# Three expert weight buffers in turn, and overflow blocks one iteration later, in a two-layer mixture-of-experts block

## The edit

Blocks are listed in one order, 0, 1, then for each x of seven: experts 2x+2 and 2x+3, extra block x. Block n takes weight buffer n mod 3, so `mix` holds expert 2 first, read before the loop once `yb3` is done, and the extra blocks all lie in buffer 1. TensorE and ScalarE follow one pattern for all blocks: gate-up of n, with the transpose of n-1 inside it, token rows where the next blocks need them, down of n-1. SyncE issues the down weights of a block behind the gate and up weights of the next. GpSimd issues the next pair of token rows once the pair before is transposed, then stores blocks up to the one that the pair stands behind. `tok` and `xsq` move out of the third buffer's place.

```diff
-BLOCKS = [(i, b) for i in range(TURNS) for b in range(3) if b < 2 or i < XB]
+BUFFERS = 3
+BLOCKS = [(e, False) for e in range(2)]
+for x in range(XB):
+    BLOCKS += [(2 * x + 2, False), (2 * x + 3, False), (x, True)]
...
+PAIRS = ["xp0"]
+PAIR_BEHIND = {}
+for n in range(NB):
+    if n + 2 < NB and BLOCKS[n + 2][1] and pair_of(n + 2) not in PAIRS:
+        PAIR_BEHIND[n] = pair_of(n + 2)
+    elif n + 1 < NB and not BLOCKS[n][1] and BLOCKS[n][0] % 2 and BLOCKS[n][0] + 1 < NE:
+        PAIR_BEHIND[n] = f"xp{BLOCKS[n][0] + 1}"
+    if n in PAIR_BEHIND:
+        PAIRS.append(PAIR_BEHIND[n])
...
-        tok = view(mix, 2048, TT, D)
+        tok = view(mix, 3 * SLOT, TT, D)
...
-        xsq = view(mix, 0, KT, T)
+        xsq = view(mix, 3 * SLOT + TT * D, KT, T)
...
+        def expert_weights(n):
+
+            b = n % BUFFERS
             return xw if b == 2 else ring[:, 3 * SLOT * b:3 * SLOT * (b + 1)]
...
+                for n, j in ((1, 1), (1, 2), (0, 0), (0, 1), (2, 0), (2, 1), (2, 2), (0, 2), (1, 0)):
+                    if n == 2:
+                        if j == 0:
+                            sp.wait_ge(DV.sem, DV.at("yb3", l))
+                    else:
+                        sp.wait_ge(PE.sem, PE.at(LAST_USE_OF_SLOT[3 * n + j], l))
+                    load(n, (j,))
+                held = None
+                for n in range(BUFFERS, NB):
...
+                    load(n, (0, 1), which)
+                    if held:
+                        load(*held)
+                    held = (n, (2,), which)
+                load(*held)
...
-                    gate_up(e0, range(KT))
-                    gate_up(e1, range(0, 6))
-                    hidden_rows(e0)
-                    gate_up(e1, range(6, KT))
-                    if x is not None:
-                        if i % 2 == 0:
-                            token_rows(i, 2)
-                        down(e0)
-                        gate_up(x, range(0, 6))
-                        hidden_rows(e1)
-                        gate_up(x, range(6, KT))
-                        down(e1)
-                        hidden_rows(x)
-                        token_rows(i + 1, 0)
-                        down(x)
...
+                token_rows("xp0")
+                for n in range(NB):
+                    gate_up(n, range(0, 6))
+                    if n:
+                        hidden_rows(n - 1)
+                    gate_up(n, range(6, KT))
+                    if n in PAIR_BEHIND:
+                        token_rows(PAIR_BEHIND[n])
+                    if n:
+                        down(n - 1)
+                hidden_rows(NB - 1)
+                down(NB - 1)
...
+                pair_rows("xp0")
+                done = 0
+                for r, name in enumerate(PAIRS[1:]):
+                    behind = [n for n in PAIR_BEHIND if PAIR_BEHIND[n] == name][0]
+                    pool.wait_ge(MP.sem, MP.at(PAIRS[r], l))
+                    pair_rows(name)
+                    while done < behind:
+                        store(done)
+                        done += 1
+                while done < NB:
+                    store(done)
+                    done += 1
```

More of the change, by code:

```diff
@@ L316, in dve_steps, with pair_of @@
     return s
-TURNS = NE // 2
-BLOCKS = [(i, b) for i in range(TURNS) for b in range(3) if b < 2 or i < XB]
+BUFFERS = 3
+BLOCKS = [(e, False) for e in range(2)]
+for x in range(XB):
+    BLOCKS += [(2 * x + 2, False), (2 * x + 3, False), (x, True)]
 NB = len(BLOCKS)
-NUMBER = {ib: n for n, ib in enumerate(BLOCKS)}
+LOADS = [len(range(i, NB, BUFFERS)) for i in range(BUFFERS)]
+LAST_BLOCK = [i + BUFFERS * (LOADS[i] - 1) for i in range(BUFFERS)]
 STORES = [len(range(i, NB, 2)) for i in range(2)]
-RAW = [(i, b) for i in range(TURNS) for b in (0, 2) if b == 0 or (i % 2 == 0 and i < XB)]
-def moe_steps():
[L330 to L335, removed]
-        if x is not None:
[L337 to L344, removed]
+def pair_of(n):
+    i, extra = BLOCKS[n]
+    return ("xx" if extra else "xp") + str(i - i % 2)
+PAIRS = ["xp0"]
[7 more added lines that the diff above has]
+        PAIRS.append(PAIR_BEHIND[n])
+def moe_steps():
+    pe, act = ["xp0"], ["xp0"]
+    for n in range(NB):
+        pair = [PAIR_BEHIND[n]] if n in PAIR_BEHIND else []
+        pe += [f"hT{n - 1}"] * (n > 0) + [f"gu{n}"] + pair + [f"d{n - 1}"] * (n > 0)
+        act += [f"hT{n - 1}"] * (n > 0) + [f"sg{n}"] + pair + [f"out{n - 1}"] * (n > 0)
+    pe += [f"hT{NB - 1}", f"d{NB - 1}"]
+    act += [f"hT{NB - 1}", f"out{NB - 1}"]
+    return pe + four("yT"), act + ["y0", "y1"], [f"h{n}" for n in range(NB)] + ["y0", "y1"]
 MOE_PE, MOE_ACT, MOE_DVE = moe_steps()
@@ L542, in part_lo @@
             return view(split_w, 2 * PART * (j % PARTS) + PART, KT, P)
-        def expert_weights(b):
+        def expert_weights(n):
+            b = n % BUFFERS
             return xw if b == 2 else ring[:, 3 * SLOT * b:3 * SLOT * (b + 1)]
@@ L569, in program @@
         ring_full = [sem(f"ring_full{i}") for i in range(SLOTS)]
-        expert_full = [sem(f"expert_slot{i}_full") for i in range(SLOTS)]
-        extra_full = [sem(f"extra_expert_{n}_full") for n in ("gate", "up", "down")]
+        expert_full = [[sem(f"expert_{n}_{b}_full") for n in ("gate", "up", "down")] for b in range(BUFFERS)]
         cleared = sem("token_rows_cleared")
@@ L674, in _ @@
                                 sp.wait_ge(ys_full[t], l * 32)
-                        nb = NUMBER[TURNS - 1, u // 3]
+                        nb = LAST_BLOCK[u // 3]
                         if l:
@@ L685, in _, with load @@
                 matrices = ("w_gate", "w_up", "w_down")
[L687 to L702, removed]
+                def load(n, parts, which=None):
+                    i, is_extra = BLOCKS[n]
+                    for j in parts:
+                        to = expert_weights(n)[:, SLOT * j:SLOT * j + SLOT]
+                        m = w[matrices[j]][l:l + 1, bass.ds(which[0], 1) if is_extra else slice(i, i + 1)]
+                        m = m.rearrange("a b p n -> p (a b n)")
+                        if n >= BUFFERS:
+                            old = n - BUFFERS
+                            sp.wait_ge(MP.sem, MP.at(f"d{old}" if j == 2 else f"gu{old}", l))
+                        full = expert_full[n % BUFFERS][j]
+                        if is_extra:
+                            sp.dma_start(to, m, cond=which[1]).then_inc(full, 16)
+                        else:
+                            sp.dma_start(to, m).then_inc(full, 16)
@@ new lines, in _ @@
+                for n, j in ((1, 1), (1, 2), (0, 0), (0, 1), (2, 0), (2, 1), (2, 2), (0, 2), (1, 0)):
+                    if n == 2:
+                        if j == 0:
+                            sp.wait_ge(DV.sem, DV.at("yb3", l))
+                    else:
+                        sp.wait_ge(PE.sem, PE.at(LAST_USE_OF_SLOT[3 * n + j], l))
+                    load(n, (j,))
+                held = None
+                for n in range(BUFFERS, NB):
+                    i, is_extra = BLOCKS[n]
+                    which = None
+                    if is_extra:
@@ L703, in _ @@
                         if i == 0:
                             sp.wait_ge(DV.sem, DV.at("rows of tokens", l))
-                            sp.wait_ge(scattered, l * 64 + 64)
                         e = sp.value_load(extra[0:1, i:i + 1], min_val=0, max_val=NE - 1)
                         used = sp.value_load(extra[0:1, XB + i:XB + i + 1], min_val=0, max_val=1)
[L708 to L713, removed]
+                        which = (e, used)
@@ L722, in _ @@
                             sp.wait_ge(ys_full[t], 64)
-                    nb = NUMBER[TURNS - 1, s // 3]
+                    nb = LAST_BLOCK[s // 3]
                     sp.wait_ge(MP.sem, MP.at(f"gu{nb}" if s % 3 < 2 else f"d{nb}", 1))
@@ L1074, in _, with token_rows @@
                     .then_inc(PE.sem, PE.one("counts"))
-                def token_rows(i, b):
-                    r = RAW.index((i, b))
+                def token_rows(name):
+                    r = PAIRS.index(name)
                     if r:
-                        old, was = RAW[r - 1]
-                        pe.wait_ge(MA.sem, MA.at(f"xx{old}" if was else f"xp{old}", l))
+                        pe.wait_ge(MA.sem, MA.at(PAIRS[r - 1], l))
                     else:
@@ L1084, in token_rows @@
                         pe.wait_ge(DV.sem, DV.at("rows of tokens", l))
-                    pe.wait_ge(raw_full, l * (16 * len(RAW)) + 16 * (r + 1))
+                    pe.wait_ge(raw_full, l * (16 * len(PAIRS)) + 16 * (r + 1))
                     for k in range(KT):
@@ L1088, in token_rows @@
                                            ident)
-                    name = f"xx{i}" if b else f"xp{i}"
                     ins.then_inc(MP.sem, MP.one(name))
                 def weights_full(n, j):
[L1093 to L1097, removed]
+                    b = n % BUFFERS
```

(86 more changed lines are left out.)

## The program it belongs to

```python
def first_block(...):
    for l in range(DEPTH):                      # 2 layers
        h = rmsnorm(x, norm1_g[l]) * (1.0 + sc1) + sh1
        x = x + g1 * token_mix(h, ...)
        h = rmsnorm(x, norm2_g[l]) * (1.0 + sc2) + sh2
        x = x + g2 * grouped_moe(h, w_router, router_bias, w_gate[l], w_up[l], w_down[l])
# grouped_moe: for each token t and each of its 2 chosen experts e
#   y[t] += weight[t, e] * ((silu(h[t] @ w_gate[e]) * (h[t] @ w_up[e])) @ w_down[e])
#   w_gate, w_up: 1024 x 512, w_down: 512 x 1024, all float32
```

## The kernel as it stood

| what | value |
|---|---|
| time, median of 3 | 2097.59 us (2095.94 to 2101.18) |
| profiled execution | 2101.24 us, span 2099.4 us |
| TensorE busy, over the span | 1885.4 us (90%) |
| gate-up matmuls from the ring (L1113) | 1024, mean 607 ns |
| down matmuls (L1137) | 512, mean 594 ns |
| stores of expert outputs (L1370) | 92, mean 541 ns on GpSimd |
| 404 to 688 us (expert loop, first layer) | DMA engines full but for two dips until 675 us, 111.77 MB |
| 1043 to 1304 us (expert loop, second layer) | DMA engines full until about 1291 us, 104.73 MB |

### Its profile

One profiled execution on the slowest core, in us unless ns is written; L12 is line 12 of the kernel. 1 busy time (PEld: TensorE's weight loads), 2 busy tenths in 40 slices (PEclk: granted clock), 3 DMA queues, 4 the chain that ended last, 5 costly groups with the idle time before them and its releaser, 6 DMA issues.

```text
span 2099.4 us, 26022 instructions
## 1 busy us (share of the span) xinstructions
PE 1885.4 (90%) x10456; PEld 1309.5 (62%) x10456; DVE 582.5 (28%) x1087; ACT 534.3 (25%) x923; POOL 81.1 (4%) x137
## 2 busy tenths in 40 slices
PE   4799998588999599999499998599979999987998
PEld 1467767333333467768333333477779997677998
DVE  1134142200000235141200000323155542235554
ACT  1001231111111200231111111315045442444543
POOL 0000000010110100000011111000000000000000
PEclk8899999699999799999699999699989999998999
DMA  9976443699998756452699996677954553222450
GB/s 390 427 312 249 182 185 130 260 424 396 416 417 344 291 191 248 185 198 116 245 424 415 421 416 276 270 311 293 367 207 165 196 205 125 90 121 110 170 200 20
DMA packets 54478, 546.30 MB, mean 260 GB/s; under 512 B 7280, under 2 KB 11632, under 8 KB 23408
## 3 DMA queue, kind: packets, MB, share of 16 engines
q1 hardware_dynamic: 42656, 505.66, 59.9%
q0 software_dynamic: 11728, 39.33, 4.9%
HBM read 590.58 MB, written 27.79 MB: 295 GB/s over the span
## 4 chain that ended last, share of the span: by engine, by line
PE 83%; DMA 7%; DVE 4%; issue 2%; DVEq 1%; ACT 1%; POOL 1%; SPq 0%; POOLq 0%; ACTq 0%; PEldq 0%
PE bank L836 26%; PE bank L1113 14%; PE bank L1137 7%; PE bank L801 6%; PE bank L802 6%; PE bank L803 6%; PE bank L846 4%; DMA ring<-in_w_up 3%; DMA ring<-in_ada 3%; PE bank L1247 2%; PE bank L950 1%; PE bank L907 1%; PE bank L1316 1%; PE bank L1230 1%; PE bank L1087 1%
## 5 line engine op out<-in xcount | busy, mean ns | idle before, releaser
L836 PE MATMUL bank<-h_t,ring 128*128 128x256 f32 (+1 forms) x1824 | 409.5, 386 | 27.3 <-DVE h_t L1930 24.0
L836 PEld LDWEIGHTS bank<-h_t,ring 128*128 128x128 f32 (+1 forms) x1824 | 348.4, 192 | 84.5 <-issue 22.9
L801 PE MATMUL bank<-split_x,split_w 128*128 128x256 f32 x1024 | 289.3, 283 | 1.1 <-DVE split_w L2198 1.1
L802 PE MATMUL bank<-split_x,split_w 128*128 128x256 f32 x1024 | 288.9, 282 | 0.0
L803 PE MATMUL bank<-split_x,split_w 128*128 128x256 f32 x1024 | 288.7, 282 | 0.0
L1113 PE MATMUL bank<-ring,h_t 128*64 128x512 f32 x1024 | 233.3, 607 | 13.5 <-DMA ring<-in_w_up 9.8
L801 PEld LDWEIGHTS bank<-split_x,split_w 128*128 128x128 f32 x1024 | 194.9, 190 | 2.9 <-DVE split_w L2198 2.9
L802 PEld LDWEIGHTS bank<-split_x,split_w 128*128 128x128 f32 x1024 | 194.9, 190 | 0.0
L803 PEld LDWEIGHTS bank<-split_x,split_w 128*128 128x128 f32 x1024 | 194.8, 190 | 0.0
L2198 DVE TENSOR_TENSOR split_w<-ring,split_w 128x1024 fp32r<-128x1024 f32 x128 | 156.3, 1225 | 92.0 <-ACT split_w L1642 91.7
L1113 PEld LDWEIGHTS bank<-ring,h_t 128*64 128x64 f32 x1024 | 84.0, 140 | 147.7 <-issue 145.9
(11 more groups left out here) (306 smaller groups left out, 1795.0 us busy)
## 6 DMA issues: line engine op xcount, KB each, us to landing
ring<-in_ada SPq DMA_DIRECT2D x48, 2048.0 KB, 13.8
ring<-in_w_gate SPq DMA_DIRECT2D x32, 2048.0 KB, 12.7
ring<-in_w_up SPq DMA_DIRECT2D x32, 2048.0 KB, 17.6
ring<-in_w_down SPq DMA_DIRECT2D x32, 2048.0 KB, 15.2
ring<-in_mlp_w SPq DMA_DIRECT2D x32, 2048.0 KB, 8.7
ring<-in_w_in SPq DMA_DIRECT2D x16, 2048.0 KB, 8.7
mix<-in_w_gate SPq DMA_DIRECT2D x14, 2048.0 KB
mix<-in_w_up SPq DMA_DIRECT2D x14, 2048.0 KB
```

The lines of the kernel that those rows point to most:

```text
L801: pe.matmul(out, hi, x_hi, start=start, stop=False, **kw)
L802: pe.matmul(out, hi, x_lo, start=False, stop=False, **kw)
L836: ins = pe.matmul(bank[0:width, place * T:place * T + T], w_ap[:, k, c0:c0 + width], rhs[:, k, :], start=(k == 0), stop=(k == nk - 1))
```

## Timing with the edit

Slower: a run takes 2.5% more time than it did.

The changed kernel takes 2152.99 us (median of 4, 2146.91 to 2154.54); the kernel before, beside it, 2098.52 us. The ratio is 1.0252, 95% interval 1.0235 to 1.0269: slower by 54 us. The profiled execution has a span of 2150.4 us.

A forecast was written before the change was run, and what follows sets the result against it. It took TensorE's chain as binding the second layer nearly throughout, with waits for weights added in the first. Eight stops of 7 us, less 18, gave +38; at 6.5 us a stop it took +34: 2131 us, range 2092 to 2152.

The forecast's parts named there:

- How long TensorE stands: At four adjacent pairs a layer, token rows land 18.3 us after the transposes, wanted after 11: TensorE stands 7 us each.
- A less crowded DMA: At each stop, token rows read over less crowded DMA engines could take about 2 us off.
- The slow matmuls behind a stop: On TensorE after each stop, a lower granted clock could add 2 us.
- The term of 6.5: The cost taken for each of eight TensorE stops, 6.5 us instead of 7, giving +34 us in all.
- The gain in the first layer: Three experts read before the loop, 6.3 MB less wanted early: the first layer falls to the second's length, 18 us less.
- The rival: Token-row reads in the expert loops land in about 4 us, no stop arises, time 2080 us; chance of faster 0.13.
- The prediction's list of pairs: In the new order, token-row pairs are transposed behind blocks 1, 2, 3, 6, 8, 9, 12, 14, 15; adjacent at 2, 3, 9, 15.
- the old code left at least 14 us: In the kernel before, where the new order has its stops, token-row reads had at least 14 us.

## Looking back

### Why the prediction was right

The main cause of the 54 us is the order of two issues on GpSimd's queue. Token rows reach TensorE two blocks (a pair) at a time, through one buffer that is free again once the pair is transposed. At four places in each layer two pairs follow in adjacent blocks. The changed kernel issues the second pair's read only after storing a block whose down product stands behind the first pair's transposes. Issuing that read ahead of the store, and nothing else, brought 2153.0 us down to 2100.8, within 0.2% of the kernel before. The prediction had named this order and these places as the cause; it forecast 2131 us, 2092 to 2152.

**How long TensorE stands.** The forecast was a read issued 5.3 us after the transposes, landing 13 us later and wanted after 11: 7 us at four places a layer. At the first of these places the transposes ended at 424.10 us, the read was issued at 429.70, 5.6 us later, and landed 13.9 us after that: 19.5 us behind the transposes, where TensorE wanted it after 11.0. The waits of TensorE (called stops here) were 8.5, 7.2, 8.2 and 7.5 us in the first layer and 8.2, 7.2, 3.4 and 3.6 in the second, at just those places, 53.6 us in all. The kernel before left such a read more room: one issued at 422.68 us, ahead of the store, was wanted at 436.99, 14.3 us later, and landed in time.

**A less crowded DMA.** Faster reads were allowed for, about 2 us a stop, the author's estimate; reads took 3.6 to 14.1 us before, and in the first layer one issued at 510.09 us, with the DMA engines 0.46 busy, landed after 4.1. The changed kernel has faster reads too: five with the engines 0.76 to 0.95 busy from issue to landing took 8.4 to 10.2 us, but TensorE waited for none of them. Among the eight reads behind the stops, faster ones came only at the last two of the second layer, which landed in 8.7 and 8.8 us, against 12.5 to 13.9 at the other six. The DMA engines were 1.01 and 0.99 busy there too, so an idler DMA is not what the trace shows at these two; why these two were faster is open.

**The slow matmuls behind a stop.** Each stop was taken at 6.5 us, the 2 us for the clock set off against faster reads. The trace of the kernel before shows such a loss: behind its stop of 8.06 us 24 gate-up matmuls were 2.9 us longer, at a granted clock of 0.65 from 498.35 to 506.53 us, and behind one of 4.56 us, at 465.80, they took 7.07 us, 1.8 longer, at 0.76. The term of 6.5 was too small. Against a loop of 264.3 us without a wait for weights or token rows (the second loop of the kernel before), the first layer's 304.1 us leave 8.4 us beyond the waits, and the second's 293.4 leave 6.9: about 1.9 us a stop on average. Read one by one, the transposes and the down product directly behind a stop were 1.7 to 2.4 us longer, and behind the 3.4 us stop not at all. A stop cost 6.7 in waiting and 1.9 in clock, 8.6 in all. Eight of them make 69 us; less the 18 us that was subtracted for the first layer, that is +51, where +34 was forecast. Had the 2 us for the clock been added with nothing set against it, the sum would have been 8 x 9, less 18, +54, but that would have been luck, since the 18 us did not come from where the forecast took them (told below). The median came out 1 us above the upper end of the stated range, 2152. The granted clock at the stop near 535 us was 0.82 during it and 0.67 in the 6 us after, with 1.97 us for transposes that take 1.09 otherwise, and 1.00 from 549 us. Behind the 3.4 us stop the trace showed no drop: the granted clock was 1.00 and the transposes took 1.09.

**The gain in the first layer.** This is the step that failed. The forecast took 18 us off for reading a third expert during routing. The sum needed the first layer's waits for weights (14.4 us before) to vanish, and they did, but not for that reason. With the stops removed by a second token-row buffer, 10.7 us of waits for weights were there again and the first loop took 279.5 us, 2.8 less than before, while the second took 266.7, 2.4 more. So without the stops the change moves nothing: 2099.7 us. Counted this way, taking the stops away brings back 52 us, just the 8 x 6.5 of the forecast, and the miss (+54 against +34) is nearly all in the 18 us. The stops themselves had given the DMA engines the time to catch up. That reading 6.3 MB early brings the first loop down to the second's length failed in two ways. With all three buffers full the DMA engines idled at the loop's start (0.66 busy over 30 us, against 1.01 before), which by estimate lost about 10 of the 15 us that 6.3 MB take at 420 GB/s; with the early read undone the loops grew by 5.6 and 5.7 us, which fits. And what binds the first layer is its amount of reading: with the extra experts' weights not read at all, the loops took 264.5 and 264.9 us and the kernel 2084.2.

**The rival.** That reads of token rows would land in about 4 us was wrong. Only the first two reads of a layer, issued while the weights queue was quiet, took 3.6 to 3.8 us (the DMA engines were 0.36 and 0.20 busy in the 9 us behind their issue); the others, beside the weights, took 8.4 to 14.6. The median over the first layer was 12.9 us, three and a half times the 3.6 of the quiet case.

**What stays open.** With two token-row buffers, reading the third expert early is worth 5.6 and 5.7 us in the two loops. Why the rest of the new order then costs as much as that gives, so that it only equals the old kernel, was not isolated. One candidate is that the first extra expert's read was issued at 400.0 us before and can be issued only after the second gate-up now, at 422.3 us; it is argued, not shown. The prediction's list of pairs also ended early: two more follow, behind blocks 18 and 20, but they are not adjacent and made no stop. That the old code left at least 14 us was right: at the eight places with the least room, 14.2 to 14.3 us lay between the issue of a read and the start of its transposes.

### What to carry to other kernels

When a pipeline is made regular, check the side queues too: in a queue that issues in order, a transfer that an engine waits for must not stand behind one that itself waits for later work of that engine; here that order cost 52 us. Compare issue time plus loaded landing time with when the data is wanted, for the two closest uses and not for the average ones. Two engines can be near their limit at once; removing one's stops shows the other's, so a gain read from one wait is an upper bound until the other engine's idle room is counted.

### What the runs showed of the hardware

- A 512 KB read of token rows took 3.6 us with the weights queue quiet and 12.5 to 14.6 us in 13 of 15 cases beside full DMA engines (0.97 busy or more from issue to landing) with two 128 KB stores issued just ahead of it on the same queue (8.7 and 8.8 in the other two). In the kernel with the read ahead of the store all loaded reads took 10.4 to 11.9 us. The store is not the whole reason: in the kernel before, a read with none just ahead of it took 12.5 us too; the nine of that kind beside full engines took 6.6 to 12.5.
- The interference works at the start as well: 6.3 MB of weights issued 0.2 us before the first token rows of a layer stretched the landing of these 512 KB from 3.6 to 11.9 us and TensorE's wait for them from 16.9 to 25.2.
- A stop of 7 to 8.5 us left the eight transposes behind it at 1.97 us instead of 1.09; after stops of 3.4 and 3.6 us they took 1.09 and 1.10. Behind the 3.6 us stop at 1269 us it was the down product that slowed, to 5.35 us from 3.65, at a granted clock of 0.74 over 1269 to 1275.5 us; from 1197 to 1201.8 us, behind the 3.4 us stop, the clock was 1.00.
